# MLP up product of a hybrid decoder layer: one level of Strassen's scheme, with x parked in DRAM

## The diff under test

Each quad's product is now one level of Strassen's scheme (the form with seven products and shared sums): seven quarter products P1 to P7 of 12 matmuls each (four blocks of depth, three each) instead of eight quarter products in four banks. VectorE forms four sums of weight quarters for each quad; four sums T1 to T4 of the normalised activations' quarters are formed once, ahead of the first quad. The products of a quad accumulate in shared PSUM banks where their sums allow it (P2 on P1, P3 on P5), VectorE gathers the rest into the four quarters, and ScalarE does relu and square. The split operands are now made in three groups of 1, 2 and 4. The residual x is stored to DRAM as its tiles are finished and loaded again around the first down parts. Quarters of tokens swap places, so the final tiles come in another order.

The orders of each engine's steps are lists now; `q` is the quad, `w` the next quad's weights, `a` the last quad's activations.

```diff
+def up_order():
+
+    steps = [("P1", 0), ("P2", 0), ("N", 7), ("P3", 0), ("P5", 0), ("P6", 0), ("P5", 1), ("P7", 0), ("P1", 1), ("P4", 0),
+             ("P6", 1), ("P2", 1), ("P7", 1), ("P5", 2), ("P4", 1), ("P3", 1)]
+    for q in range(2, QUADS):
+        steps += [("P1", q), ("P6", q), ("P2", q), ("P7", q)]
+        if q + 1 < QUADS:
+            steps.append(("P5", q + 1))
+        steps += [("P4", q), ("P3", q)]
+    return steps
...
+def up_dve_order():
+
+    steps = [("Sum", 1, "S1"), ("Sum", 1, "S3"), ("T", 3), ("Tlo", 1), ("Sum", 1, "S2"), ("Sum", 1, "S4"), ("Tlo", 2),
+             ("Wlo", 1, "S1"), ("Tlo", 3), ("V", 0), ("C12", 0), ("Wlo", 1, "f1"), ("Tlo", 4), ("U3", 0), ("C22", 0),
+             ("Wlo", 1, "S24"), ("Alo", 0, "A22"), ("Wlo", 1, "f2"), ("Alo", 0, "A1"), ("C21", 0), ("AS", 0, "S1"),
+             ("AS", 0, "S3"), ("AS", 0, "S2"), ("AS", 0, "S4"), ("V", 1), ("Sum", 2, "S1"), ("Sum", 2, "S3"),
+             ("Sum", 2, "S2"), ("Sum", 2, "S4"), ("Wlo", 2, "S1"), ("U3", 1), ("C22", 1), ("Alo", 0, "S"), ("Wlo", 2, "f1"),
...
+    for q in range(2, QUADS):
+        a, w = q - 1, q + 1
+        more = w < QUADS
+        steps += [("C12", a), ("AS", a, "S1"), ("AS", a, "S3"), ("AS", a, "S2"), ("AS", a, "S4"), ("Alo", a, "A22")]
+        if more:
+            steps.append(("Sum", w, "S1"))
+        steps += [("Alo", a, "A1"), ("V", q)]
+        steps += [("Sum", w, "S3"), ("Sum", w, "S2"), ("Sum", w, "S4"), ("Wlo", w, "S1")] if more else [("B", 0)]
+        steps += [("U3", q), ("C22", q)]
+        if more:
+            steps.append(("Wlo", w, "f1"))
+        steps += [("Alo", a, "S"), ("C21", q)]
+        if more:
+            steps += [("Wlo", w, "f2"), ("Wlo", w, "S24")]
+    a = QUADS - 1
+    return steps + [("C12", a), ("AS", a, "S1"), ("AS", a, "S3"), ("AS", a, "S2"), ("AS", a, "S4"), ("Alo", a, "A22"),
+                    ("Alo", a, "A1"), ("Alo", a, "S")]
...
+def up_act_order():
+
+    steps = [("p1", 0), ("relu", 0, "A22"), ("sq", 0, "A22"), ("Whi", 1, "S1"), ("N", 7), ("Thi", 1), ("Thi", 2), ("Thi", 3),
...
+    for q in range(2, QUADS):
+        a, w = q - 1, q + 1
+        more = w < QUADS
+        steps += [("relu", a, "A12"), ("sq", a, "A12"), ("p1", q), ("Ahi", a, "A1")]
+        steps += [("Whi", w, "f1"), ("Whi", w, "S1")] if more else [("B", 0)]
+        steps += [("relu", q, "A22"), ("Ahi", a, "S"), ("sq", q, "A22")]
+        if more:
+            steps += [("Whi", w, "f2"), ("Whi", w, "S24")]
+        steps += [("relu", q, "A11"), ("Ahi", q, "A22"), ("sq", q, "A11"), ("relu", q, "A21"), ("sq", q, "A21")]
+    a = QUADS - 1
+    return steps + [("relu", a, "A12"), ("sq", a, "A12"), ("Ahi", a, "A1"), ("Ahi", a, "S")]
...
+    x_rows = nc.dram_tensor("x_rows", (TT, P, D), f32).ap()
...
-    a_sq = [at(f"a_sq{j}", [P, HALF], f32, 98 + 2 * j) for j in range(4)]
-    a_sum = [at(f"a_sum{j}", [P, HALF], f32, 150 + 2 * j) for j in range(4)]
-    a_hi = [at(f"a_hi{i}", [P, HALF], f32r, 158 + 4 * i) for i in range(7)]
-    a_lo = [at(f"a_lo{i}", [P, HALF], f32r, 160 + 4 * i) for i in range(7)]
+    asq = at("asq", [P, 4, HALF], f32, 98)
+    A_PLACE = {"A11": 0, "A12": 1, "A21": 2, "A22": 3}
+    a_hi = at("a_hi", [P, 7, HALF], f32r, 162)
+    a_lo = at("a_lo", [P, 7, HALF], f32r, 176)
+    a_f = at("a_f", [P, 7, HALF], f32, 176)
...
+    T1_f, T1_lo = quarter_at("T1_f", f32, 64), quarter_at("T1_lo", f32r, 64)
+    T4_hi, T1_hi, T2_hi = quarter_at("T4_hi", f32r, 72), quarter_at("T1_hi", f32r, 80), quarter_at("T2_hi", f32r, 88)
+    T2_lo, T4_lo = quarter_at("T2_lo", f32r, 190), quarter_at("T4_lo", f32r, 198)
+    T_RAW = {1: T1_f, 2: hT_f[:, 0:4, :], 3: act_late[:, 0:4, late], 4: hT_f[:, 4:8, :]}
+    T_HI_LO = {1: (T1_hi, T1_lo), 2: (T2_hi, T2_lo), 3: (act_hi[:, 0:4, late], act_lo[:, 0:4, late]), 4: (T4_hi, T4_lo)}
...
+        def up_bank(q, name):
+
+            if name in ("P1", "P2"):
+                return psG[q % 2][:]
+            if name in ("P3", "P5") and (q or name == "P5"):
+                return psS[0][:, (q % 2) * HALF:(q % 2 + 1) * HALF]
+            return psO[:, 1 if name == "P3" else q % 2, :]
...
+        def up_right(name):
+
+            if name in ("P5", "P6", "P7", "P4"):
+                return T_HI_LO[{"P5": 1, "P6": 2, "P7": 3, "P4": 4}[name]]
+            ks, tok = {"P1": (slice(0, 4), early), "P2": (slice(4, 8), early), "P3": (slice(4, 8), late)}[name]
+            return act_hi[:, ks, tok], act_lo[:, ks, tok]
...
+            for t in range(TT):
+                sp.wait_ge(tile_out, G_XO[1] + t + 1)
+                sp.dma_start(x_rows[t], X[:, t, :]).then_inc(x_spilled[t // 2], 16)
+            for q in range(2, QUADS):
+                sp.wait_ge(up_done, up_count(q - 2, "P2"))
+                up_load(q, 0)
+                sp.wait_ge(up_done, up_count(q - 2, "P4"))
+                up_load(q, 1)
...
+            def x_return(t, half, i):
+                cs = (early, late)[half]
+                sp.dma_start(X[:, t, cs], x_rows[t][:, cs]).then_inc(x_back[i], 16)
...
+            sp.wait_ge(up_done, up_count(QUADS - 2, "P3"))
+            w_quarter("B11", B11, 0, 1, 0)
             gain(4, f_gain, g_final)
-            sp.wait_ge(lo_done, B_BLOCKS + C_MLP + 2 * QUADS)
-            w_quarter("B21", B21, 0, 1, 0)
-            sp.wait_ge(tile_done, G_MLP + 4 * QUADS - 2)
+            sp.wait_ge(up_done, up_count(QUADS - 1, "P6"))
+            for t in range(4, TT):
+                x_return(t, 0, 0)
+            w_quarter("B21", B21, 0, 0, 0)
+            sp.wait_ge(up_done, up_count(QUADS - 1, "P2"))
             op_load(0)
             op_load(1)
-            sp.wait_ge(tile_done, G_MLP + 4 * QUADS)
-            w_quarter("B12", B12, 0, 0, 1)
-            w_quarter("B22", B22, 0, 1, 1)
+            sp.wait_ge(up_done, UP_PRODUCTS)
+            w_quarter("B12", B12, 0, 1, 1)
+            w_quarter("B22", B22, 0, 0, 1)
             op_load(2)
+            for t in range(4, TT):
+                x_return(t, 1, 1)
+            for t in range(4):
+                sp.dma_start(X[:, t, :], x_rows[t]).then_inc(x_back[1], 16)
...
+            def up_product(q, name):
+
+                (wh, wl), (th, tl) = up_weight(q, name), up_right(name)
+                opens = name in ("P1", "P5", "P6") or (name == "P3" and not q)
+                for k in range(4):
+                    cs = slice(k * P, (k + 1) * P)
+                    for r, (a, b) in enumerate(((wh, th), (wh, tl), (wl, th))):
+                        mm = nc.tensor.matmul(up_bank(q, name), a[:, cs], b[:, k, :], start=(opens and k == 0 and r == 0),
+                                              stop=(k == 3 and r == 2), skip_group_check=True)
+                mm.then_inc(up_done, 1)
+
+            for name, q in up_order():
...
+                elif name == "P2":
+                    pe.wait_ge(p1_out, q + 1)
+                    up_product(q, name)
...
+                elif name == "P4":
+                    pe.wait_ge(up_lo["f2"], q + 1)
+                    pe.wait_ge(u3_made, q + 1)
+                    if not q:
+                        pe.wait_ge(t_lo, 4)
+                    up_product(q, name)
...
+                elif name == "P7":
+                    pe.wait_ge(up_lo["f2"], q + 1)
+                    pe.wait_ge(v_made, q + 1)
+                    if not q:
+                        pe.wait_ge(t_lo, 3)
+                    up_product(q, name)
...
+            def up_norm_act(t):
+                n = N_X + t
+                src = psS[n % 2][:].rearrange("p (k t) -> p k t", t=P)
+                tok = slice(t * P, (t + 1) * P)
+                if t < TT // 2:
+                    norm_hi(n, act_tile(t))
+                    nc.scalar.activation(hT_f[:, :, tok], src, ACT.Copy).then_inc(late_f, 1)
+                else:
+                    act.wait_ge(n_tr, n + 1)
+                    nc.scalar.activation(act_hi[:, 4:8, tok], src[:, 4:8, :], ACT.Copy).then_inc(n_hi, 1)
+                    nc.scalar.activation(act_late[:, 0:4, tok], src[:, 0:4, :], ACT.Copy).then_inc(late_f, 1)
...
+                elif kind == "Thi":
+                    if q == 3:
+                        act.wait_ge(n_lo, N_X + TT)
+                    else:
+                        act.wait_ge(t_sum, 3 * (TT // 2 - 1) + {1: 1, 2: 2, 4: 3}[q])
+                        act.wait_ge(x_spilled[{1: 2, 2: 3, 4: 1}[q]], 32)
+                    nc.scalar.activation(T_HI_LO[q][0], T_RAW[q], ACT.Copy).then_inc(t_hi, 1)
...
+                elif kind == "p1":
+                    act.wait_ge(up_done, up_count(q, "P1"))
+                    if q:
+                        act.wait_ge(a_sum, 4 * (q - 1) + 2)
+                    nc.scalar.activation(a_tile("A21"), up_bank(q, "P1"), ACT.Copy).then_inc(p1_out, 1)
...
+            def t_sums(s):
+
+                n = N_X + TT // 2 + s
+                tok, tok_e = slice(HALF + s * P, HALF + (s + 1) * P), slice(s * P, (s + 1) * P)
```

(242 more changed lines are left out.)

188 lines of the change are left out of this document (117 added, 71 removed), and 5 rows, old and new, of the table steps.

## The program it belongs to

```python
def _rmsnorm(x, g):
    y = x * lax.rsqrt(jnp.mean(x * x, axis=-1, keepdims=True) + EPS) * g
    return y

def _sq_relu_mlp(h, w_up, w_down):          # h (1024, 1024), w_up (1024, 4096), w_down (4096, 1024)
    a = jax.nn.relu(h @ w_up)
    return (a * a) @ w_down

    x = x + _hybrid_mixer(_rmsnorm(x, g_mix), w_in, b_forget, w_out)
    x = x + _cross_attention(_rmsnorm(x, g_xattn), m, w_xq, w_xk, w_xv, w_xo)
    x = x + _sq_relu_mlp(_rmsnorm(x, g_mlp), w_up, w_down)
    return _rmsnorm(x, g_final)
```

## Where the time went without the edit

| what | before |
|---|---|
| median of 3 runs | 1639.39 us |
| the profiled execution, its own time | 1640.04 us |
| its span in the profile | 1638.4 us |
| TensorE busy | 1607.9 us (98%) |
| VectorE busy | 880.4 us (54%) |
| ScalarE busy | 646.4 us (39%) |
| DMA traffic | 204.76 MB, mean 125 GB/s |
| a 1 MB load of w_down, issue to landing (median) | 10.0 us |

### Its profile

The page is one execution under the profiler, slowest core; times in us unless marked ns, Lnnn a source line. Parts: engine busy times, 40 slices in busy tenths (PEclk is TensorE's granted clock), DMA queues, the critical chain, the costliest instruction groups (busy, mean ns, idle before and its releaser), DMA issues.

```text
span 1638.4 us, 22256 instructions
## 1 busy us (share of the span) xinstructions
PE 1607.9 (98%) x8360; PEld 1369.3 (84%) x8360; DVE 880.4 (54%) x1511; ACT 646.4 (39%) x1092; POOL 121.1 (7%) x228
## 2 busy tenths in 40 slices
PE   6999999999999999999999999999999999999998
PEld 5888888888888788898888888888888888888886
DVE  6544444444444543662254464555555567676876
ACT  5645545555454642441133343343433431212113
POOL 0000000000000000000000002333333320000000
PEclk9999999999999899999999999999999999999999
DMA  5211111010010242151100214666666799675754
GB/s 187 54 27 28 28 26 28 14 36 21 27 28 14 73 134 64 55 171 45 61 29 1 65 52 135 218 224 218 217 212 208 249 374 341 230 281 205 259 204 154
DMA packets 153103, 204.76 MB, mean 125 GB/s; under 512 B 8208, under 2 KB 93328, under 8 KB 153008
## 3 DMA queue, kind: packets, MB, share of 16 engines
q1 hardware_dynamic: 135104, 144.95, 27.1%
q0 software_dynamic: 17920, 58.73, 10.2%
HBM read 140.61 MB, written 63.57 MB: 125 GB/s over the span
## 4 chain that ended last, share of the span: by engine, by line
PE 92%; DVE 3%; ACT 3%; issue 1%; DMA 0%; SPq 0%; DVEq 0%
PE psG L746 14%; PE psG L728 11%; PE psG L729 11%; PE psG L730 11%; PE psS L1147 9%; PE psO L939 7%; PE psO L1147 5%; PE psG L1147 5%; PE psS L869 4%; PE psG L845 3%; PE psS L758 2%; PE psS L757 2%; PE psG L1069 2%; PE psG L1071 2%; PE psG L1070 2%; PE psS L774 1%
## 5 line engine op out<-in xcount | busy, mean ns | idle before, releaser
L728 PE MATMUL psG<-act_hi,w_hi 128*128 128x512 f32 x640 | 249.3, 389 | 0.0
L730 PE MATMUL psG<-act_hi,w_lo 128*128 128x512 f32 x640 | 249.0, 389 | 0.0
L729 PE MATMUL psG<-act_lo,w_hi 128*128 128x512 f32 x640 | 249.0, 389 | 0.0
L939 PEld LDWEIGHTS psO<-V,pT 128*128 128x128 f32 x1152 | 147.8, 193 | 16.5 <-ACT pT L1265 6.6
L714 POOL DMA_DIRECT2D op_rows<-a_hi x112 | 60.6, 541 | 1221.6 <-DVE a_lo L1455 1186.2
L939 PE MATMUL psO<-V,pT 128*128 128x64 f32 x1152 | 145.3, 272 | 2.4 <-ACT pT L1265 2.3
L746 PE MATMUL psG<-act_hi,w_lo 128*128 128x512 f32 x344 | 144.1, 419 | 0.0
L1265 ACT ACTIVATE pT<-psS 128x128 f32<-128x128 f32 (+7 forms) x128 | 79.9, 624 | 160.9 <-PE psS L869 160.7
L746 PE MATMUL psG<-act_hi,w_hi 128*128 128x512 f32 x344 | 142.0, 413 | 0.0
L730 PEld LDWEIGHTS psG<-act_hi,w_lo 128*128 128x128 f32 x640 | 120.2, 188 | 25.1
L728 PEld LDWEIGHTS psG<-act_hi,w_hi 128*128 128x128 f32 x640 | 120.2, 188 | 25.0
(11 more groups left out here) (263 smaller groups left out, 3159.4 us busy)
## 6 DMA issues: line engine op xcount, KB each, us to landing
act_hi<-op_rows SPq DMA_DIRECT2D x38, 1024.0 KB, 7.4
op_rows<-a_hi POOLq DMA_DIRECT2D x112, 256.0 KB, 2.9
op_rows<-a_lo POOLq DMA_DIRECT2D x112, 256.0 KB, 3.3
act_lo<-op_rows SPq DMA_DIRECT2D x18, 1024.0 KB, 7.4
raw<-in_w_up_dram SPq DMA_DIRECT2D x32, 512.0 KB, 4.7
raw<-in_w_in_dram SPq DMA_DIRECT2D x22, 512.0 KB, 4.0
qB<-in_w_down_dram SPq DMA_DIRECT2D x8, 1024.0 KB, 10.0
act_late<-in_w_down_dram SPq DMA_DIRECT2D x8, 1024.0 KB, 11.1
```

Source lines behind the costliest of these rows:

```text
L728: nc.tensor.matmul(dst, sh, mh, start=(k == 0), stop=False)
L729: nc.tensor.matmul(dst, sh, ml, start=False, stop=False)
L730: mm = nc.tensor.matmul(dst, sl, mh, start=False, stop=(k == n - 1))
L939: mm = nc.tensor.matmul(psO[:, u % 2, 0:HEAD], pT[:, b * P:(b + 1) * P], V[par][:, b, h * HEAD:(h + 1) * HEAD], start=(b == 0), stop=(b == ...
```

## Measured

The edit cost 3.4% of the run time.

The kernel takes 1695.4 us, median of four runs (1692.83 to 1699.41), against 1639.52 before: 1.0343 times as long, 95% interval 1.0319 to 1.0367. The forecast was 1612 us, so the direction was wrong too. The profiled execution took 1699.41 us, its span is 1697.5.

A forecast was written before the change was run, and what follows sets the result against it. The prediction took TensorE to bound the kernel where the change acts, in the up product. Its sum was 1639.4 - 43.5 + 1 + 8 + 4 + 2.5 = 1611.4, rounded to 1612 us, between 1602 and 1628.

The forecast's parts named there:

- Saving of the matmuls: Up product: 84 matmuls replace 96 in each of 16 quads, 192 fewer at 0.2267 us, 43.5 us off the path.
- VectorE's work: Each quad: 13 small operations 9.0 us, activations' low parts 4.2, weights' 4.3; 17.5 us within TensorE's 19.0.
- way to a slower kernel: Up product: waits add 5.5 us to VectorE's work, a quad takes 23 us, the kernel 1674; slower given chance 0.05.
- Steady quads: Up product: gathered banks come some 0.8 us or more before their product wants them; 1 us charged in all.
- The start: Start of the up product: last token tile transposed, summed and split four times while few products are ready; about 8 us.
- The last quad: Both engines stop for the first down operand, its weights landing some 10 us after issue, ahead of a needed sum; about 4 us.
- The opening of the down product: Where the down product opens, the DMA is already full and 4 MB of x come back on top; about 2.5 us.

## Looking back

### Why the prediction was wrong

The forecast was 1612 us, 27 less than before; the kernel took 1695.4, 56 more. The main cause: in each quad the sums of the activations may be written only once the low parts of the quad before have been stored to DRAM, because both use the same SBUF. That wait closes a loop through VectorE, ScalarE's copy of P1, product P2 and back, and a quad takes 24.2 us instead of 19.04. With the wait taken away, at the same DMA traffic (the high parts stored twice, the low ones of the sums not at all), the kernel took 1635.3 us instead of 1695.4; with the low store issued ahead of the high one and the sums waiting for it alone, all else kept, 1649.9.

- **Saving of the matmuls, 43.5 us: held.** The forecast took 192 matmuls off the path at 0.2267 us each. A product of 12 matmuls takes 2.72 us after the change, and the 84 of a quad need 19.04; with the wait gone the quads ran at 19.5 us each, at full clock.
- **VectorE's work, 17.5 us of a quad's 19.0: held.** It was busy 16.4 us a quad, and with the wait gone it worked 83% of the time without holding TensorE up. The forecast's way to a slower kernel was that waits for other engines add 5.5 us to VectorE's work; its 23 us a quad are close to the 24.2 measured by luck, since the wait that does it is for a DMA. A slower kernel was given a chance of 0.05.
- **Steady quads, 1 us in all: the step that failed.** The forecast walked one quad in program order and found each gathered bank ready before its product wants it, but it has no term for when the place that an operation writes is free. The wait for the store stood in the full diff. Thirteen quads lost 315 - 13 x 19.04 = 67.5 us, of which the run without the wait leaves some 6. Of TensorE's time there 315 - 272.3 = 42.7 us are standing still; the rest, 272.3 - 247.5 = 24.8 us, are matmuls at a lowered clock, for which the forecast had no term either. The walk among the engines was nearly right: without the wait a quad lost 0.5 us.
- **The start, 8 us: mis-sized.** The forecast charged the last token tile's transposing, summing and splitting. P2 of the second quad starts 41.0 us after the up product does, where the ten products ahead of it need 27.2: 13.8 us. TensorE stands still for 8.7 of them: 4.2 for VectorE's low parts of the last tile and of T1, and 3.1 and 1.4 for ScalarE's copies of P1, which the forecast didn't count. Two products take 4.45 and 4.25 us instead of 2.72, 3.3 us of lowered clock. This is read from the trace; no run undid the start.
- **The last quad, 4 us:** 2.0 measured. With the wait for the store gone it came out near the forecast: ScalarE waits 4.8 us for the first weights of the down product, and the last P2's start to the end of the up product is some 5 us longer than its products. That the slow quads gave the load more time is the likely reason for the 2.0, not shown by itself.
- **The opening of the down product, 2.5 us: mis-sized, the second step that failed.** The down product lost 18.0 us (322.9 against 304.9): TensorE waits 13.4 us for operands, and most of the rest is slower matmuls behind the two waits. That the DMA was already full was read rightly; but then 4 MB more cost their own time, by estimate 10 us at the 402 GB/s that the trace shows there. Parking x in the kernel before, with nothing else changed, cost 10.8 us; not loading it back, on top of the removed wait, saved 13.0. Loading it later in the same queue saved nothing (1695.4 us): it is the bytes, not their place. The Trainium skill, "DMA: Bandwidth & Descriptors", section "Issuing engines are not separate DMA queues", says that DMAs from all engines run on the same 16 DMA engines and interleave; the trace agrees: from 1366 to 1388 us loads issued from SyncE took 81.0% of these engines' time and stores issued from GpSimd 23.5%, 402 GB/s together.

By the change's own trace: 43.5 us saved, against 13.8 + 1.3 (the first steady quad) + 67.5 + 2.0 at the up product and 18.0 at the down product, is a loss of 59.1; the spans differ by 1697.5 - 1638.4 = 59.1. The forecast charged 15.5 us against the same 43.5.

What stays open: with the wait and the loads of x both taken away the kernel took 1622.3 us, still 10 over the forecast; its down product is 4.1 us longer than before (1.7 us of waiting for its first operand, and a stop of 2.1 us for which the trace names no cause) and its up product 21.5 us longer than its 1344 matmuls (326.2 against 304.7). Start and end of the up product account for most of the 21.5, by the trace alone. Whether a layout with the sums in a place of their own, computing everything, would reach the 1635 us wasn't tried.

### What to carry to other kernels

When an engine's steps are walked through in a forecast, ask of each not only what it reads but when the last reader of the place it writes has finished, and count a DMA store among the readers: a store that must land before the next round writes is a link of the loop, with its whole landing time. If such a store can't be avoided, issue it ahead of the stores that are waited for later, and wait for it alone; here that was worth 45.5 us. And where a stage starts with the DMA full, charge extra bytes at the full rate, wherever they stand in the queue: here 4 MB cost 10.8 to 13.0 us.

### What the runs showed of the hardware

A short stop costs TensorE more than its length. In the change's steady quads it stood still for about 3 us a quad, and product P2, the twelve matmuls behind the stop, took 4.1 to 5.3 us from its start to the next product's in twelve of the thirteen quads instead of 2.72, where twice 2.72 would be all of them at the 1.2 GHz level; the granted clock over the thirteen quads was 0.92, and 1.00 in the same stretch once the wait was gone. The Trainium skill, "TensorE: Matmul & The Clock Gate", Part 1, says the clock falls to half when the array idles and is given back by activity; the trace agrees: behind a stop of 3.1 us at the start of the up product the matmuls stood 0.43 us apart, and 0.23 again before that product ended. In the thirteen quads 24.8 us went to slow matmuls beside 42.7 us of standing still.

Of two 1 MB stores issued 0.74 us apart from one queue, the first landed 6.2 us after its issue and the second 8.6 (medians of 16; on the chain of waits the second took 7.5 to 9.9). With the order turned round the two figures changed places: the place in the queue decides what a waiting engine pays.
